# Moving the next tile's RMSNorm and the previous tile's pooling into the head loop of a projection stage

## The chip, the cores and the metric

The kernel runs on all 8 cores of one Trainium2 chip as one program. Two cores share each of the four sequences of the batch, one its first and one its second half. The metric is the device time of the slowest core, in microseconds.

## The reference

A two-layer decoder trunk, x of 4 x 8192 x 1024. What matters here is the beginning of layer 0: an RMSNorm, one input projection of 2048 columns, and what is made of them.

```python
hn = rmsnorm(h, mix_norm[l])                  # x * rsqrt(mean(x^2) + eps) * gain
z = hn @ w_in                                 # 1024 -> 2048
u = z[..., :512]                              # pooling branch, 4 groups of 128
q, k, v = 3 x 512 columns                     # 4 heads
# pooling: for g, w in enumerate((2, 4, 8, 16)):
#   mean of the last w tokens of u_g, minus u_g; then a 128x128 map per group, times a scale
q, k = rope_partial(q), rope_partial(k)
# causal differential attention on q, k, v; [pooled, attention] @ w_out; residual
```

Then come a squared-ReLU MLP, a Conformer convolution module, a second MLP and a final RMSNorm, each in later stages of the kernel.

## The kernel before

The program is a list of operations in Python. `P.add(engine, fn, reads, writes)` appends an operation to the list of its engine and works out, from the names it reads and writes, what it must wait for. Each engine then runs its list in the order of the calls: pe (TensorE), act (ScalarE), dve (VectorE), pool (GpSimd) and sp (the DMA queue). An operation whose inputs are not ready holds up all that stand behind it on its engine. Nothing reorders the lists.

Nine stages follow each other with a barrier between them. Only the first, `phase1`, is touched. It keeps everything with channels on the partitions and tokens along the free axis, and goes through 17 tiles: 8 "pre" tiles (7 of 512 tokens, one of 384), for which only K and V are made, and 9 "loc" tiles (a halo tile of 128 tokens and 8 of 512), for which also Q and the pooling branch are made. Tiles are numbered 0 to 16 here; tile 8 is the halo tile.

For each tile there are two parts.

`stage_a(i)` is the RMSNorm: eight squares on ScalarE (L478), one chain of eight matmuls against a matrix of 1/1024 into PSUM bank 0 (L404), then Ln (L407) and Exp (L410) on ScalarE for the reciprocal root, and eight multiplies on VectorE (L482) that write hn in bf16.

`stage_b(i)` is the projection. For each of four heads h it calls `rope_chunk` for K, with `v_block(h)` between its projection and its rotation, and, in a loc tile, `rope_chunk` for Q with `u_chunk(h)` in between. A projection (L499, L529) is eight matmuls that need all eight pieces of hn. ScalarE evicts the result (L510, L532, L544); a further matmul with a permutation matrix rotates it (L514); VectorE multiplies by cos and sin, t1 (L516) and t2 (L518); GpSimd adds the two (L520). After the heads the stores to KT, V4 and QT are issued by sp. Then, in a loc tile, comes the pooling of the same tile: for each group of window w, log2(w) sums on GpSimd (L582: 1, 2, 3 and 4 of them), the scaled difference on VectorE (L587; in the first full loc tile three small operations more, L591 to L596), a matmul with the 128x128 map into bank 0 (L598) and its eviction by ScalarE (L600). L603 carries the last 16 columns of u to the next tile's buffer, and L605 stores the result.

The loop (L614 to L620) calls, for tile i, `stage_a(i + 1)`, `load_cs(i + 1)`, `load_x(i + 2)` and `stage_b(i)`. So hn of a tile is complete in the queues before the projections of the tile ahead of it start. The GpSimd queue also issues the weight loads at the beginning, each waiting for the one before.

Of the kernel before, what the change touches and what calls it, by code (L numbers as in the profile page):

```python
# [10 lines left out]
AF = mybir.ActivationFunctionType  # L11
ALU = mybir.AluOpType
# [229 lines left out]
def build_program(phases=ALL_PHASES, dump=(), dbg=None):  # L242
    dbg = dbg or {}
    nc = bass.Bass("TRN2", target_bir_lowering=False)
    dr = {}
# [49 lines left out]
    with ExitStack() as stack:  # L295
# [117 lines left out]
        def phase1():  # L413
            with ExitStack() as st:
# [56 lines left out]
                def stage_a(i):  # L471
                    kind, off, n = tiles[i]
                    s = i % 2
                    xs = xt[s]
                    xres = "xt%d" % s
                    hn = hnd[s]
                    for c in range(8):
                        P.add("act", lambda e, c=c: e.activation(out=sq[:, c, :n], in_=xs[:, c, :n], func=AF.Square),  # L478
                              reads=[xres], writes=["sq%d" % c])
                    emit_rstd("n", lambda c: sq[:, c, :n], 8, n, 0, 0, 0, rstd[:, :n], rtmp[:, :n], None, "rstd")  # L480
                    for c in range(8):
                        P.add("dve", lambda e, c=c: e.scalar_tensor_tensor(out=hn[:, c, :n], in0=xs[:, c, :n], scalar=gcol(0, c),  # L482
                                                                           in1=rstd[:, :n], op0=ALU.mult, op1=ALU.mult),
                              reads=[xres, "rstd", "vec"], writes=["hn%d_%d" % (s, c)])

                def stage_b(i):
                    kind, off, n = tiles[i]
                    s = i % 2
                    hn = hnd[s]
# [57 lines left out]
                    for h in range(4):  # L547
                        rope_chunk(1024 + h * 128, krot[s][:, h, :n], "krot%d" % s,
                                   between=(lambda h=h: v_block(h)) if h < nb else None)
                        if is_loc:  # L550
                            rope_chunk(512 + h * 128, qrot[s][:, h, :n], "qrot%d" % s, between=lambda h=h: u_chunk(h))
                    for h in range(4):
                        P.add("sp", lambda e, h=h: e.dma_start(out=dr["KT"][h, :, koff:koff + n], in_=krot[s][:, h, :n]),
                              reads=["krot%d" % s], dma="krot%d" % s)
# [2 lines left out]
                                                              in_=vbuf[:, 0:nb, h * 128:(h + 1) * 128]),  # L557
                              reads=["vbuf"], dma="vbuf")
                    if not is_loc:
                        return  # L560
                    for h in range(4):
                        P.add("sp", lambda e, h=h: e.dma_start(out=dr["QT"][h, :, off:off + n], in_=qrot[s][:, h, :n]),
                              reads=["qrot%d" % s], dma="qrot%d" % s)
                    for g, w in enumerate(POOL_WINDOWS):
                        ug = ures + "_%d" % g
                        lvl = 1
                        k = 0
                        src = None
                        srcres = None
                        while lvl < w:  # L570
                            lo = -(w - 2 * lvl)
                            dst = wk[k % 2]
# [25 lines left out]
                        P.add("pe", lambda e, g=g: e.matmul(psum[:, 0, :n], poolw[:, g, :], pooled[:, g, :n], start=True, stop=True),  # L598
                              reads=["pooled%d" % g, "poolw"], writes=["ps0"])
                        P.add("act", lambda e, g=g: e.activation(out=cata[:, g, :n], in_=psum[:, 0, :n], func=AF.Identity, scale=vcol(VC_PSCALE, g)),  # L600
                              reads=["ps0", "vec"], writes=["cata"])
                    nub = ubuf[1 - us]
                    P.add("dve", lambda e: e.tensor_copy(out=nub[:, :, 0:16], in_=ub[:, :, n:n + 16]),  # L603
                          reads=[ures] + [ures + "_%d" % g for g in range(4)], writes=["ubuf%d" % (1 - us)])
                    P.add("sp", lambda e: e.dma_start(out=dr["catT"].rearrange("(g p) t -> p g t", p=128)[:, 0:4, off:off + n], in_=cata[:, :, :n]),  # L605
                          reads=["cata"], dma="cata")

                nt = len(tiles)
                load_x(0)
                load_cs(0)  # L610
                if nt > 1:
                    load_x(1)
                stage_a(0)
                for i in range(nt):  # L614
                    if i + 1 < nt:
                        stage_a(i + 1)
                        load_cs(i + 1)
                    if i + 2 < nt:
                        load_x(i + 2)
                    stage_b(i)  # L620
                P.barrier()

        def phase2():
# [626 lines left out]
```

How the kernel before makes its waits and increments, by code:

```python
                def body(eng, ops=ops):  # L191
                    waited = {}
                    for op in ops:
                        need = {}
                        for d in op.deps:
                            if d.sem is None:
                                continue
                            k = id(d.sem)
                            if k not in need or need[k][1] < d.val:
                                need[k] = (d.sem, d.val)
                        for k, (sem, val) in need.items():
                            if waited.get(k, 0) < val:
                                eng.wait_ge(sem, val)
                                waited[k] = val
                        if op.fn is None:
                            continue
                        ins = op.fn(eng)
                        if op.is_dma:
                            ins.then_inc(op.sem, 16)
                        elif op.observed:
                            ins.then_inc(op.sem, 1)
```

## Time and profile before

| | us |
|---|---|
| median of the 2 runs | 6891.82 |
| lowest and highest run | 6616.23, 7167.41 |
| the profiled execution | 6621.65 |
| its span on the slowest core | 6620.1 |
| PE busy in it | 5444.7 |
| ScalarE busy | 2766.5 |
| VectorE busy | 1637.4 |
| GpSimd busy | 264.5 |

The profile is of one execution, on the slowest of its cores. Its own time is 6621.65 us, of which 6620.1 lie between the first and the last instruction. PE is TensorE's matmuls. A wait is given as the idle time of an engine just before an instruction, with what released it. The profile's page divides the span into 40 slices of 165.5 us; the first stage is the first four and a half of them.

### The profile page before, as it was taken

Reading aid. Unit: us, or ns where it says so; the run is one execution under the profiler, and the core shown is the slowest. Engines: PE = TensorE matmul, PEld = TensorE weight load, DVE = VectorE, ACT = ScalarE, POOL = GpSimd, SP = SyncE. Lnnn points to the kernel's source line nnn. Section 1 sums busy time; section 2 is a strip of 40 time slices with the busy share of each in tenths; the row PEclk is TensorE's granted clock in tenths of the full one; section 3 lists DMA queues with packets and bytes.
Section 4 is the critical chain, followed back from the end, with each engine's and each line's share of the span. In section 5 each row is a group of like instructions: output and inputs, shape, how many; then the busy total and the mean of one; then the engine's idle time right before and its main releaser. Section 6 shows DMA issues by size and latency. Waiting matters only on the chain.

```text
span 6620.1 us, 72679 instructions; the slowest of 8 cores (6589.5 to 6620.1 us)
## 1 busy us (share of the span) xinstructions
PE 5444.7 (82%) x25784; PEld 2064.2 (31%) x25784; DVE 1637.4 (25%) x2668; ACT 2766.5 (42%) x3418; POOL 264.5 (4%) x280
## 2 busy tenths in 40 slices
PE   4766699989999999997779989967578774998898
PEld 1322222222222222222234444432233331443343
DVE  2433111111111111111422222222422331222333
ACT  2333377777777777775211111122122331111222
POOL 1233200000000000000000000000000000000000
PEclk8877799989989998998889999988799997999999
DMA  6422200000000000002752252221212213423221
GB/s 146 121 86 73 79 5 4 3 31 5 4 30 6 4 3 6 5 4 64 259 140 96 82 137 96 81 85 58 84 39 77 77 54 93 108 96 104 81 96 58
DMA packets 302831, 443.45 MB, mean 67 GB/s; under 512 B 50896, under 2 KB 159376, under 8 KB 301456
## 3 DMA queue, kind: packets, MB, share of 16 engines
q1 hardware_dynamic: 284144, 392.38, 17.9%
q0 software_dynamic: 18336, 46.44, 4.3%
q8 instruction: 215, 3.52, 0.2%
q14 instruction: 136, 1.11, 0.1%
HBM read 327.53 MB, written 157.68 MB: 73 GB/s over the span
## 4 chain that ended last, share of the span: by engine, by line
PE 69%; ACT 12%; DMA 7%; DVE 5%; issue 5%; POOL 1%; ACTq 0%; SPq 0%; DVEq 0%; POOLq 0%
PE psum L896 14%; PE psum L882 12%; PE psum L700 10%; ACT pT_u L685 8%; PE psum L1035 7%; PE psum L674 6%; PE psum L703 6%; PE psum L964 4%; PE psum L499 3%; DMA wdn_u<-w_down 3%; PE psum L1082 2%; PE psum L404 2%; POOL wk_u L582 1%; PE psum L816 1%; PE psum L529 1%
## 5 line engine op out<-in xcount | busy, mean ns | idle before, releaser
L685 ACT ACTIVATE pT_u<-psum,kbias_sb_u 128x1024 bf16<-128x1024 f32 (+1 forms) x1152 | 1192.0, 1041 | 404.3 <-PE psum L703 308.2
L700 PE MATMUL psum<-pT_u,v_u 128*128 128x512 bf16 (+3 forms) x3456 | 1012.2, 377 | 30.4 <-DVE pT_u L688 14.6
L896 PE MATMUL psum<-act_u,wdn_u 128*128 128x512 bf16 (+1 forms) x4352 | 913.6, 372 | 101.7 <-DMA wdn_u<-w_down 53.7
L885 ACT ACTIVATE rl_u<-psum 128x512 f32<-128x512 f32 (+1 forms) x544 | 314.4, 578 | 1463.0 <-PE psum L882 1417.3
L674 PE MATMUL psum<-qt_u,kt_u 64*128 64x512 bf16 (+3 forms) x3456 | 678.6, 374 | 181.6 <-ACT pT_u L685 145.8
L703 PE MATMUL psum<-pT_u,cst_u 128*32 128x512 bf16 (+3 forms) x3456 | 662.9, 380 | 0.0
L685 ACT ACTIVATE pT_u<-psum 128x1024 bf16<-128x1024 f32 (+1 forms) x576 | 548.4, 952 | 147.6 <-PE psum L703 130.6
L896 PEld LDWEIGHTS psum<-act_u,wdn_u 128*128 128x128 bf16 x4352 | 415.1, 98 | 600.2 <-issue 130.0
L882 PE MATMUL psum<-hnb_u,wgB_u 128*128 128x512 bf16 x2048 | 448.5, 381 | 91.1 <-DMA wgB_u<-w_up 74.8
L887 DVE TENSOR_TENSOR act_u<-rl_u 128x512 bf16<-128x512 f32 (+1 forms) x544 | 361.6, 668 | 621.4 <-ACT rl_u L885 621.0
L882 PE MATMUL psum<-hnb_u,wgA_u 128*128 128x512 bf16 (+1 forms) x2304 | 462.4, 363 | 33.0 <-DMA hnb_u<-hn 33.0
L1035 PE MATMUL psum<-gbuf_u,dg_u 128*128 128x512 bf16 x1984 | 432.5, 380 | 46.0 <-DVE dg_u L1010 46.0
L688 DVE TENSOR_TENSOR pT_u<-pT_u,cst_u 128x256 bf16<-128x256 bf16 x132 | 38.6, 292 | 1511.6 <-ACT pT_u L685 1511.6
L703 PEld LDWEIGHTS psum<-pT_u,cst_u 128*32 128x32 bf16 x3456 | 167.1, 94 | 698.5 <-issue 694.9
L899 DVE TENSOR_TENSOR hr_u<-psum,hr_u 128x512 f32<-128x512 f32 (+1 forms) x272 | 181.7, 668 | 810.7 <-PE psum L896 810.7
L674 PEld LDWEIGHTS psum<-qt_u,kt_u 64*128 64x128 bf16 x3456 | 194.0, 93 | 593.0 <-issue 578.3
L700 PEld LDWEIGHTS psum<-pT_u,v_u 128*128 128x128 bf16 x3456 | 201.5, 98 | 433.5 <-issue 417.9
L964 PE MATMUL psum<-hn_u,wgA_u 128*128 128x512 bf16 (+1 forms) x1152 | 254.8, 389 | 72.2 <-DVE hn_u L952 71.2
L882 PEld LDWEIGHTS psum<-hnb_u,wgB_u 128*128 128x128 bf16 x2048 | 201.1, 98 | 336.2 <-issue 97.5
L882 PEld LDWEIGHTS psum<-hnb_u,wgA_u 128*128 128x128 bf16 x2304 | 215.4, 98 | 277.6 <-issue 37.9
L499 PE MATMUL psum<-hn_sb_u,wgA_u 128*128 128x512 bf16 (+2 forms) x1120 | 255.2, 379 | 33.6 <-DMA wgA_u<-w_in 23.1
L1035 PEld LDWEIGHTS psum<-gbuf_u,dg_u 128*128 128x128 bf16 x1984 | 192.8, 97 | 284.6 <-issue 49.2
(117 smaller groups left out, 3247.0 us busy)
## 6 DMA issues: line engine op xcount, KB each, us to landing
hnb_u<-hn SPq DMA_DIRECT2D x32, 1024.0 KB, 12.2
hr_u<-hA SPq DMA_DIRECT2D x16, 2048.0 KB, 10.6
hr_u<-hB SPq DMA_DIRECT2D x16, 2048.0 KB, 10.8
hA<-hr_u SPq DMA_DIRECT2D x16, 2048.0 KB, 7.8
xt_u<-xT_loc SPq DMA_DIRECT2D x8, 2048.0 KB, 10.1
xr_u<-xT_loc SPq DMA_DIRECT2D x8, 2048.0 KB, 10.4
hA<-xr_u SPq DMA_DIRECT2D x8, 2048.0 KB, 9.7
hn<-hno_u SPq DMA_DIRECT2D x16, 1024.0 KB, 5.3
```

Of the source, the lines that this page charges most:

```text
L499: ins = e.matmul(psum[:, bank, :n], win[:, c, ocol:ocol + 128], hn[:, c, :n], start=(c == 0), stop=(c == 7))
L674: P.add("pe", lambda e, m=m, bank=bank: e.matmul(psum[:, bank, c0:n], kt[hs][m * 64:(m + 1) * 64, kb * 128:(kb + 1) * 128], qt[qs][m * 64: ...
L685: P.add("act", lambda e: e.activation(out=pt[:, :, c0:n], in_=psum[:, b0:b0 + 2, c0:n], func=AF.Exp, bias=bias, scale=scale), reads=["ps%d ...
L700: e.matmul(psum[:, 4 + m, c0:n], v4[hs][:, kb, :], pt[:, m, c0:n], start=first, stop=last, skip_group_check=True)
L703: ins = e.matmul(psum[32 * m:32 * m + 32, 6, c0:n], cst[:, ONES, 0:32], pt[:, m, c0:n], start=first, stop=last, skip_group_check=True, til ...
L882: ins = e.matmul(psum[:, bank, :n], wup[:, c, j * 128:(j + 1) * 128], hnb[s_][:, c, :n], start=(c == 0), stop=(c == 7))
L885: P.add("act", lambda e, bank=bank, u=u: e.activation(out=rl[u][:, :n], in_=psum[:, bank, :n], func=AF.Relu), reads=["ps%d" % bank], write ...
L887: P.add("dve", lambda e, j=j, u=u: e.tensor_tensor(out=a_[:, j, :n], in0=rl[u][:, :n], in1=rl[u][:, :n], op=ALU.mult), reads=["rl%d" % u], ...
L896: ins = e.matmul(psum[:, bank, :n], wdn[:, j, oc * 128:(oc + 1) * 128], a_[:, j, :n], start=(j == 0), stop=(j == 15))
L899: P.add("dve", lambda e, oc=oc, bank=bank: e.tensor_tensor(out=hr[s_][:, oc, :n], in0=psum[:, bank, :n], in1=hr[s_][:, oc, :n], op=ALU.add ...
L964: ins = e.matmul(psum[:, bank, :n], pw1[:, k, col:col + 128], hnb[:, k, :n], start=(k == 0), stop=(k == 7))
L1035: ins = e.matmul(psum[:, bank, :n], dg[:, k * 8 + c, :], gbuf[s_][:, c, 2 + k:2 + k + n], start=(k == 0), stop=(k == CONV_K - 1))
```

## The change

`stage_a` no longer adds its operations but returns four closures: `a0` (the squares and the averaging matmuls), `a1` (Ln and Exp), and two that add four of the eight hn multiplies each. The pooling of a tile becomes five closures: one for each group, and one for the store. `stage_b(i, pend_a, pend_p)` pops one closure of each list at the end of each head: those of the next tile's norm, and those of the previous tile's pooling. What is left is added behind `stage_b`. The pooling matmul uses PSUM bank 7, which `u_chunk` also uses, in place of bank 0. The copy of u's last 16 columns moves ahead of the pooling. The number of operations and of DMAs is unchanged.

```diff
-                    for c in range(8):
-                        P.add("act", lambda e, c=c: e.activation(out=sq[:, c, :n], in_=xs[:, c, :n], func=AF.Square), ...
-                    emit_rstd("n", lambda c: sq[:, c, :n], 8, n, 0, 0, 0, rstd[:, :n], rtmp[:, :n], None, "rstd")
-                    for c in range(8):
-                        P.add("dve", ... hn[:, c, :n] ...
-                def stage_b(i):
+                    def a0():
+                        for c in range(8):
+                            P.add("act", lambda e, c=c: e.activation(out=sq[:, c, :n], in_=xs[:, c, :n], func=AF.Square), ...
+                        def mm(e):
+                            for c in range(8):
+                                ins = e.matmul(psum[:, 0, :n], cavg[:, 0, :], sq[:, c, :n], start=(c == 0), stop=(c == 7))
+                            return ins
+                        P.add("pe", mm, reads=["sq%d" % c for c in range(8)] + ["cavg"], writes=["ps0"])
+                    def a1():
+                        P.add("act", ... func=AF.Ln ...
+                        P.add("act", ... func=AF.Exp ...
+                    def hstt(c0):
+                        def f():
+                            for c in range(c0, c0 + 4):
+                                P.add("dve", ... hn[:, c, :n] ...
+                        return f
+                    return [a0, a1, hstt(0), hstt(4)]
+
+                def stage_b(i, pend_a, pend_p):
...
                         if is_loc:
                             rope_chunk(512 + h * 128, qrot[s][:, h, :n], "qrot%d" % s, between=lambda h=h: u_chunk(h))
+                        if pend_a:
+                            pend_a.pop(0)()
+                        if pend_p:
+                            pend_p.pop(0)()
...
-                    for g, w in enumerate(POOL_WINDOWS):
+                    nub = ubuf[1 - us]
+                    P.add("dve", lambda e: e.tensor_copy(out=nub[:, :, 0:16], in_=ub[:, :, n:n + 16]), ...
+                    def pool_group(g, w):
...
-                        P.add("pe", lambda e, g=g: e.matmul(psum[:, 0, :n], poolw[:, g, :], pooled[:, g, :n], start=True, stop=True),
+                        P.add("pe", lambda e, g=g: e.matmul(psum[:, 7, :n], poolw[:, g, :], pooled[:, g, :n], start=True, stop=True),
...
+                    steps = [(lambda g=g, w=w: pool_group(g, w)) for g, w in enumerate(POOL_WINDOWS)]
+                    def fin():
+                        P.add("sp", ... catT ...
+                    steps.append(fin)
+                    return steps
...
-                stage_a(0)
+                for f in stage_a(0):
+                    f()
+                pend_p = []
                 for i in range(nt):
+                    pend_a = []
                     if i + 1 < nt:
-                        stage_a(i + 1)
+                        pend_a = stage_a(i + 1)
                         load_cs(i + 1)
                     if i + 2 < nt:
                         load_x(i + 2)
-                    stage_b(i)
+                    new_p = stage_b(i, pend_a, pend_p)
+                    while pend_a:
+                        pend_a.pop(0)()
+                    while pend_p:
+                        pend_p.pop(0)()
+                    pend_p = new_p
+                while pend_p:
+                    pend_p.pop(0)()
```

## Rows read from the trace of the kernel before

**Rows 1.** Spans of the cores: the slowest one.

```profile
core 5: 6620.1 us, clock 0.918
```

**Rows 2.** Busy us (instructions) of PE, PEld, DVE, ACT, POOL by stretch; clock, DMA share, GB/s.

```profile
359.14:415.96 56.82, 35.49 (x148) 14.78 (x149) 18.95 (x29) 17.77 (x30) 21.23 (x18) 0.80 0.27 84
0.00:747.00 747.00, 448.90 (x1908) 191.09 (x1908) 247.54 (x413) 230.92 (x412) 227.10 (x216) 0.82 0.36 100
```

**Rows 3.** PE by line and shape, 60 to 746: busy, mean ns; idle before.

```profile
L404 PE MATMUL psum<-sq_u,cavg_u 128*128 128x512 bf16 x104 | 44.9, 610 | 71.6 <-ACT sq_u L478 71.6
...
L598 PE MATMUL psum<-pooled_u,poolw_u 128*128 128x512 bf16 x32 | 18.3, 572 | 128.0 <-DVE pooled_u L587 73.9 <-DVE ubuf_u L603 42.9 <-DVE pooled_u L596 11.2
...
L598 PE MATMUL psum<-pooled_u,poolw_u 128*128 128x128 bf16 x4 | 1.0, 254 | 7.5 <-DVE pooled_u L587 4.9 <-DVE ubuf_u L603 2.5
```

**Rows 4.** PE in order of time, a loc tile: start, us; idle before in brackets.

```profile
377.86 1.89 PE L499 MATMUL psum<-hn_sb_u,wgA_u 128*128 128x512 bf16 x8
...
385.20 1.89 PE L499 MATMUL psum<-hn_sb_u,wgA_u 128*128 128x512 bf16 x8
...
392.32 0.38 PE L514 MATMUL psum<-qkb_u,cst_u 128*128 128x512 bf16 x1
...
415.96 3.57 PE L404 MATMUL psum<-sq_u,cavg_u 128*128 128x512 bf16 x8 [5.08 <-ACT sq_u L478]
```

**Rows 5.** PE in order of time: first matmuls of tiles and of norms.

```profile
72.21 3.57 PE L499 MATMUL psum<-hn_sb_u,wgA_u 128*128 128x512 bf16 x8 [23.09 <-DMA wgA_u<-w_in]
...
102.54 3.57 PE L499 MATMUL psum<-hn_sb_u,wgA_u 128*128 128x512 bf16 x8 [5.61 <-DVE t_u L516]
...
134.08 1.89 PE L499 MATMUL psum<-hn_sb_u,wgA_u 128*128 128x512 bf16 x8
...
177.79 3.02 PE L404 MATMUL psum<-sq_u,cavg_u 128*128 128x512 bf16 x8 [4.77 <-ACT sq_u L478]
...
223.72 2.72 PE L404 MATMUL psum<-sq_u,cavg_u 128*128 128x384 bf16 x8 [3.92 <-ACT sq_u L478]
226.24 3.55 PE L499 MATMUL psum<-hn_sb_u,wgA_u 128*128 128x512 bf16 x8
...
245.39 1.46 PE L499 MATMUL psum<-hn_sb_u,wgA_u 128*128 128x384 bf16 x8
...
268.30 3.57 PE L404 MATMUL psum<-sq_u,cavg_u 128*128 128x512 bf16 x8 [8.56 <-ACT sq_u L478]
271.66 1.06 PE L499 MATMUL psum<-hn_sb_u,wgA_u 128*128 128x128 bf16 x8
...
304.88 1.89 PE L499 MATMUL psum<-hn_sb_u,wgA_u 128*128 128x512 bf16 x8
```

**Rows 6.** PE in order of time: the last tile's first projection and its pooling.

```profile
695.76 3.62 PE L499 MATMUL psum<-hn_sb_u,wgA_u 128*128 128x512 bf16 x8
...
731.89 0.59 PE L598 MATMUL psum<-pooled_u,poolw_u 128*128 128x512 bf16 x1 [4.20 <-DVE pooled_u L587]
...
745.27 0.59 PE L598 MATMUL psum<-pooled_u,poolw_u 128*128 128x512 bf16 x1 [5.35 <-DVE ubuf_u L603]
```

**Rows 7.** GpSimd in order of time.

```profile
103.19 2.94 POOL L520 TENSOR_TENSOR krot_u<-t_u 128x512 bf16<-128x512 f32 x2 [0.66 <-DVE t_u L518]
...
393.70 1.26 POOL L520 TENSOR_TENSOR qrot_u<-t_u 128x512 bf16<-128x512 f32 x1 [2.41 <-DVE t_u L518]
...
398.15 1.04 POOL L582 TENSOR_TENSOR wk_u<-wk_u 128x512 f32<-128x512 f32 x1
399.33 1.56 POOL L582 TENSOR_TENSOR wk_u<-ubuf_u 128x518 f32<-128x518 f32 x1
```

**Rows 8.** VectorE in order of time.

```profile
104.10 6.55 DVE L482 SCALAR_TENSOR_TENSOR hn_sb_u<-xt_u,vecs_u,rstd_u 128x512 bf16<-128x512 f32 x8
...
135.91 5.39 DVE L482 SCALAR_TENSOR_TENSOR hn_sb_u<-xt_u,vecs_u,rstd_u 128x512 bf16<-128x512 f32 x8 [13.06 <-ACT rstd_u L410]
...
392.81 0.69 DVE L518 TENSOR_TENSOR t_u<-psum,cs_u 128x512 f32<-128x512 f32 x1 [0.56 <-PE psum L514]
```

More of the change, by code:

```diff
@@ L476, in stage_a @@
                     hn = hnd[s]
-                    for c in range(8):
-                        P.add("act", lambda e, c=c: e.activation(out=sq[:, c, :n], in_=xs[:, c, :n], func=AF.Square),
-                              reads=[xres], writes=["sq%d" % c])
-                    emit_rstd("n", lambda c: sq[:, c, :n], 8, n, 0, 0, 0, rstd[:, :n], rtmp[:, :n], None, "rstd")
-                    for c in range(8):
-                        P.add("dve", lambda e, c=c: e.scalar_tensor_tensor(out=hn[:, c, :n], in0=xs[:, c, :n], scalar=gcol(0, c),
-                                                                           in1=rstd[:, :n], op0=ALU.mult, op1=ALU.mult),
-                              reads=[xres, "rstd", "vec"], writes=["hn%d_%d" % (s, c)])
@@ L486, in stage_b @@
-                def stage_b(i):
+                    def a0():
+                        for c in range(8):
+                            P.add("act", lambda e, c=c: e.activation(out=sq[:, c, :n], in_=xs[:, c, :n], func=AF.Square),
+                                  reads=[xres], writes=["sq%d" % c])
+                        def mm(e):
+                            ins = None
+                            for c in range(8):
+                                ins = e.matmul(psum[:, 0, :n], cavg[:, 0, :], sq[:, c, :n], start=(c == 0), stop=(c == 7))
+                            return ins
+                        P.add("pe", mm, reads=["sq%d" % c for c in range(8)] + ["cavg"], writes=["ps0"])
@@ new lines, in a1 @@
+                    def a1():
+                        P.add("act", lambda e: e.activation(out=rtmp[:, :n], in_=psum[:, 0, :n], func=AF.Ln, bias=epsb[:, 0:1], scale=1.0),
+                              reads=["ps0", "epsb"], writes=["rstd_t"])
+                        P.add("act", lambda e: e.activation(out=rstd[:, :n], in_=rtmp[:, :n], func=AF.Exp, scale=-0.5),
+                              reads=["rstd_t"], writes=["rstd"])
+                    def hstt(c0):
+                        def f():
+                            for c in range(c0, c0 + 4):
+                                P.add("dve", lambda e, c=c: e.scalar_tensor_tensor(out=hn[:, c, :n], in0=xs[:, c, :n], scalar=gcol(0, c),
+                                                                                   in1=rstd[:, :n], op0=ALU.mult, op1=ALU.mult),
+                                      reads=[xres, "rstd", "vec"], writes=["hn%d_%d" % (s, c)])
+                        return f
@@ L559, in stage_b @@
                     if not is_loc:
-                        return
+                        return []
                     for h in range(4):
@@ L563, in stage_b @@
                               reads=["qrot%d" % s], dma="qrot%d" % s)
-                    for g, w in enumerate(POOL_WINDOWS):
+                    nub = ubuf[1 - us]
+                    P.add("dve", lambda e: e.tensor_copy(out=nub[:, :, 0:16], in_=ub[:, :, n:n + 16]),
+                          reads=[ures] + [ures + "_%d" % g for g in range(4)], writes=["ubuf%d" % (1 - us)])
+                    def pool_group(g, w):
                         ug = ures + "_%d" % g
@@ L597, in stage_b @@
                                   reads=["ptmp0", "ptmp1"], writes=["pooled%d" % g])
-                        P.add("pe", lambda e, g=g: e.matmul(psum[:, 0, :n], poolw[:, g, :], pooled[:, g, :n], start=True, stop=True),
[L599 to L606, printed above, removed]
+                        P.add("pe", lambda e, g=g: e.matmul(psum[:, 7, :n], poolw[:, g, :], pooled[:, g, :n], start=True, stop=True),
+                              reads=["pooled%d" % g, "poolw"], writes=["ps7"])
+                        P.add("act", lambda e, g=g: e.activation(out=cata[:, g, :n], in_=psum[:, 7, :n], func=AF.Identity, scale=vcol(VC_PSCALE, g)),
+                              reads=["ps7", "vec"], writes=["cata"])
+                    steps = [(lambda g=g, w=w: pool_group(g, w)) for g, w in enumerate(POOL_WINDOWS)]
+                    def fin():
+                        P.add("sp", lambda e: e.dma_start(out=dr["catT"].rearrange("(g p) t -> p g t", p=128)[:, 0:4, off:off + n], in_=cata[:, :, :n]),
+                              reads=["cata"], dma="cata")
+                    steps.append(fin)
+                    return steps
                 nt = len(tiles)
```

## The prediction

> **What bounds the kernel now.** I first read the spans of the cores, to know what a stretch of one core is worth [rows 1]: the slowest core took 6620.1 us. The diff touches only the first stage, so next I read busy time by stretch [rows 2]. The stage ends at about 747 us, and TensorE (PE) is busy for 449 of them, more than any other engine. One full local tile takes 56.82 us, with PE busy for 35.5; no other engine is busy for more than 21.23. So each has room, and the question is what PE waits for. The table by line and shape [rows 3] tells: between 60 and 746 us it waits 71.6 us ahead of the norm's averaging matmuls, L404, for ScalarE's squares, and 128.0 + 7.5 us ahead of the pooling matmuls, L598. Together 207 us. That is the pot out of which the change could pay.
>
> The order of PE in time [rows 4] shows where these waits lie. A head step (K, V, rotation, Q, u, rotation) takes 385.20 - 377.86 = 7.34 us at full clock, four of them 29.4 us. The last ends at 392.5; then nothing but pooling and the next norm's squares until 415.96.
>
> **What decides the change.** An engine takes its instructions in program order, and program order is the order of the P.add calls. The change moves calls in groups, and each group holds a whole chain. `a0` adds eight squares and, at once, the matmuls that need all eight. `pool_group` adds the window sums (GpSimd), the pooled difference (VectorE) and at once the matmul that needs it. So PE comes to a moved matmul right after a head's last rotation, and stands there while the chain runs; the next head's projections are queued behind it. The chain cannot have begun earlier, because the sums stand behind that same head's q rotation add on GpSimd, which waits for VectorE's t2, which waits for the rotation matmul. The work is interleaved, but hardly overlapped.
>
> **One steady local tile, after (tiles 10 to 15, six of them).**
> - Projections: 4 x 7.34 = 29.4.
> - Head 0 with `a0`: the squares start behind u's eviction, as they start behind v's eviction in the tiles before the local ones, where the wait ahead of 177.79 is 4.77 [rows 5]. It stays. The averaging matmuls follow at half clock, about 3.4 (3.57 at 268.30 [rows 5]); 0.3 for the clock's return and 0.25 for pooling matmul 0, whose chain (about 4 us) fits under the squares: 8.7.
> - Heads 1 to 3: the wait for group 0 behind the last rotation is 4.20 today [rows 6] (t2, q's add of 1.26, one sum of 1.04, the difference of 0.69 [rows 7]). Each further sum adds 1.18, the spacing at 398.15 and 399.33 [rows 7]; groups 1, 2, 3 have 2, 3, 4 sums. Waits of 5.4 + 6.6 + 7.8 = 19.8. The matmuls themselves 3 x 0.25 = 0.75.
> - VectorE against GpSimd: four hn multiplies now run in each of heads 2 and 3 while GpSimd makes its adds. One sum that met one VectorE operation took 1.56 (with its neighbours at 1.04), so lost 0.52; two rotation adds that met two hn multiplies took 2.94 where 2.53 is normal, and eight multiplies 6.55 against 5.39 [rows 7, 8]. That is 0.2 to 0.5 per multiply; I take 0.35 x 8 = 2.8. Bounds 0 (all of it in VectorE's slack) and 5.4 (eight multiplies of 0.67 in full).
> - Clock: after each wait of this length PE resumes at half clock. The first eight projection matmuls take 3.57 (at 72.21, 102.54) instead of 1.89, and after 223.72 the low clock held for the 2.72 and 3.55 of two groups [rows 5]. So a resumption costs 1.5 to 2.9; I take 2.0. Three new ones: 6.0.
> Sum 67.4, against 56.8 before: +10.6 a tile, +64 for six. The old tile paid the fixed part of the pooling chain (4.20) once and then let GpSimd run ahead, one group behind the other; the new one pays it after every head.
>
> The Trainium skill, page "SBUF — State Buffer", section "Who interferes with whom", speaks against the change: a VectorE instruction with two SBUF inputs and a GpSimd instruction that reads SBUF exclude each other, and the second one blocks in full. The 1.56 us sum agrees in kind. Taken in full it would make the term 5.4 in place of 2.8 and the whole forecast 18 us longer.
>
> **Other local tiles.** Tile 9 pools the narrow halo tile: its waits, all 7.5 us today [rows 3], I put at 12.9 for heads 1 to 3 (fixed part 3.2, 0.54 a sum; bounds 7.5 and 19.8). 29.4 + 8.7 + 12.9 + 0.4 + 2.8 + 6.0 = 60.2 against 57.6: +2.6. The four small fix-ups of the first real tile, 1.3 us, move on to the next tile's account: +1.3 there. Tile 16 has no next norm: 29.4 + head 0 (4.2 + 0.25 + 2.0) + 19.8 + 0.75 + 4.0 = 60.4; its own pooling then follows, as today, but without the q add in front: 1.3 + (745.27 - 731.89) + 0.6 = 15.3 [rows 6]. 75.7 against 745.86 - 695.76 = 50.1: +25.6.
>
> **The tiles that only make K and V.** Before, hn of the next tile was made by VectorE early in this tile's projections. Now its last four multiplies stand behind the last head's t2, and the next tile's first matmul needs all eight: t2 ends 1.0 to 1.3 us after the last rotation (392.81 is 0.5 after it [rows 8], and the four multiplies of head 2 push it), then 4 x 0.67, then 0.5 lost to GpSimd: a new wait of 4.6 at every tile boundary (bounds 3.8 and 5.5), and one more resumption at half clock, 2.0. In the local tiles this wait is hidden under that for pooling group 3 (7.8); here nothing hides it. A full tile: four heads 14.7 + 4.77 + 3.4 + 0.3 + 4.6 + 2.0 = 29.7, against (226.24 - 134.08)/4 = 23.04 today [rows 5].
> - Tile 0: GpSimd's first adds come only after its weight issues, and VectorE is held with them; that covers the 8.2 us of tile 1's norm, hidden today in the wait for the first weights. Today VectorE's multiplies start at 104.10 behind the last t2 [rows 8]. Now one pair t1, t2 (1.2) falls between the two fours: 104.1 - 1.2 + 6.5 + 1.2 = 110.6 for the start of tile 1, against 102.54: +8.1.
> - Tile 1: 29.6 against 31.5, since today's waits there for its x load; the later squares find it landed. -2.0.
> - Tiles 2 to 5: 4 x 6.65 = +26.6. Tile 6, whose successor is 384 wide: 14.7 + 3.9 (the wait at 223.72) + 3.0 + 3.9 + 2.0 = 27.5 against 19.15: +8.3.
> - Tile 7: 11.0 for its narrower heads, 2.7 for the halo's norm, 2.2 for its hn: 15.9 against 26.3, for the squares of the first local tile move behind the halo tile's first head, and with them today's 8.56 wait for a load (268.30): -10.4. Tile 8 (halo): 16.8 + 8.2 + 3.7 + 2.0 = 30.7 against 304.88 - 271.66 = 33.2 with its own pooling in it: -2.5.
> Together +28.1.
>
> The loads and stores are the same DMAs. The x and cos/sin loads are queued as before ahead of the stores of the current tile and are needed later than today, so I cost them at nothing; the V stores of a tile must land before the next tile's first v eviction, which comes 10 us behind the last rotation, where one of today's tiles waits; up to 1 us for each of 8 tiles in the range. The switch of the pooling matmul from bank 0 to bank 7 costs nothing: u's eviction is long done.
>
> **Sum.** 28.1 + 2.6 + 64 + 1.3 + 25.6 = 121.6 us more. The profiled execution took 6621.65 us: 6743 us, 1.8% slower. (The median of the two runs shown, 6891.82, lies between that time's like, 6616.23, and one of 7167.41; I forecast the like of the first.)
>
> **The rivals.**
> - Exclusion in full, or a slower return of the clock. For: 2.72 + 3.55 at low clock behind 223.72. About 32 resumptions (8 early, 24 in tiles 9 to 16) x 0.9 = +29, and +18 for exclusion: 6761 to 6790. If the clock stayed low through a whole head step of 7.34, each of the 32 would cost 5.3 more, 6910; against it stand the starts at 72.21 and 102.54, where it was back after eight matmuls.
> - Cheaper waits: no loss between VectorE and GpSimd (-20) and the clock kept in the shorter of the new waits, say half of the 32 (-32): 6690. For: after waits of about 2 us it is kept; against: the 3.92 wait ahead of 223.72 lost it.
> - The other side, real overlap. If PE did not stand at the moved matmuls, because the chains had run during the head step before, a local tile would be 29.4 + 1.7 + 0.9 = 32.0 (-24.8 each, seven) and an early one 16.4 (-6.6 each, eight): about 6395. It decides as soon as a chain begins 7.3 us, one head step, before its matmul stands in the queue. Here both are added by the same call, and today's PE waits at exactly such places; I see no way to it.
> - The change does nothing: old and new waits cancel. The squares' wait does (4.77 either way); the pooling waits would have to stay at 16 a tile. 6622.
>
> **How the numbers follow.** Chances: forecast (6715 to 6770) 0.5; exclusion or slow clock (6760 to 6910) 0.22; cheaper waits (6660 to 6715) 0.17; cancelling 0.07; overlap 0.04. Two per cent, about what a measurement of this kernel can tell from no change, is 132 us, so 6754 is the bound, within the upper part of my forecast: slower 0.4, same 0.56, faster 0.04. Range 6680 to 6810.
>
> **What would show it.** The first stage ending at 868 instead of 747, all else unchanged in length. Local tiles of 67 us. In PE's order, four waits a tile, of 4.8, 5.4, 7 and 9, the last three ahead of the pooling matmul; waits of 4 to 5 us ahead of a K projection, released by hn_sb, in the early tiles, half clock behind them. It is wrong if PE's waits at the pooling matmuls total less than the 135 us of today, or if K projections start without a wait.

## The result

| | before | after |
|---|---|---|
| median of all executions, us | 6956.8 (10) | 7118.99 (13) |
| lowest, us | 6616.23 | 6765.53 |
| median core of a die that kept its clock, us | 6601 to 6617 | 6746 to 6772 |
| ratio | | 1.025, 95% interval 1.0204 to 1.0297 |

The kernel became slower by 2.5% (2.3% by the lowest executions, 149 us). In many executions of either kernel one or both dies (cores 0 to 3, cores 4 to 7) had a lower granted clock and took 3 to 9% longer, so whole times below are those of the median core of a die that kept its clock.

The forecast was 6743 us, 121 us more, with 0.56 on "within 2%". The sign, the place and the mechanism were right. The size was about 30 us short, which put the result on the other side of the 2% line.

The page of the changed kernel has its loss where it was expected: the first stage reaches into the sixth slice of the span (slices of 173.6 us here), where before it ended in the fifth (165.5 us). GpSimd, whose busy share reaches a tenth in the first stage alone, shows it; the second view is that of before.

```profile
PE   3665679999998999997679989867588766998998
...
POOL 1123310000000000000000000000000000000000
PEclk8877869989998998998889999978799988887888
```

```profile
POOL 1233200000000000000000000000000000000000
```

A second trace of the changed kernel is the one that the rest of this section reads. Busy time by stretch (PE, PEld, DVE, ACT, POOL; clock, DMA share, GB/s), the first stage and all behind it, first before, then after, each on its core 6:

```profile
0.00:749.16 749.16, 447.44 (x1908) 190.86 (x1909) 247.69 (x415) 230.92 (x412) 227.08 (x216) 0.82 0.36 104
749.16:6589.50 5840.34, 4991.87 (x23876) 1873.86 (x23876) 1389.25 (x2253) 2535.47 (x3006) 37.39 (x64) 0.93 0.21 63
```

```profile
0.00:903.80 903.80, 498.17 (x1908) 202.16 (x1909) 298.65 (x415) 229.15 (x412) 246.91 (x216) 0.81 0.30 86
903.80:6746.50 5842.70, 4983.89 (x23876) 1871.41 (x23876) 1390.36 (x2253) 2537.20 (x3006) 37.40 (x64) 0.93 0.21 63
```

The first stage is 154.6 us longer, the rest 2.4 us. With the same instruction counts PE is busy for 51 us more (matmuls at half clock), VectorE for 51 more and GpSimd for 20 more (they hold each other up, as an experiment below shows). One steady local tile of the changed kernel, PE in order of time:

```profile
554.25 3.34 PE L486 MATMUL psum<-sq_u,cavg_u 128*128 128x512 bf16 x8 [4.77 <-ACT sq_u L480]
557.38 0.63 PE L625 MATMUL psum<-pooled_u,poolw_u 128*128 128x512 bf16 x1
...
570.88 0.59 PE L625 MATMUL psum<-pooled_u,poolw_u 128*128 128x512 bf16 x1 [5.50 <-DVE pooled_u L614]
571.26 3.62 PE L518 MATMUL psum<-hn_sb_u,wgA_u 128*128 128x512 bf16 x8
...
588.61 0.58 PE L625 MATMUL psum<-pooled_u,poolw_u 128*128 128x512 bf16 x1 [7.99 <-DVE pooled_u L614]
588.99 3.42 PE L518 MATMUL psum<-hn_sb_u,wgA_u 128*128 128x512 bf16 x8
...
607.45 0.58 PE L625 MATMUL psum<-pooled_u,poolw_u 128*128 128x512 bf16 x1 [9.43 <-DVE ubuf_u L588]
607.83 3.62 PE L518 MATMUL psum<-hn_sb_u,wgA_u 128*128 128x512 bf16 x8
```

Four waits, 4.77, 5.50, 7.99 and 9.43 us, where [rows 4, 6] show one block of pooling waits and one for the squares. The tile takes 68.2 us (554.25 to 622.44), against 56.82 [rows 2]. Behind each pooling wait eight projection matmuls run at half clock (3.4 to 3.6 instead of 1.89); behind the wait for the squares the eight averaging matmuls do (3.34). In the early tiles a wait appeared that before has not: the first K projection stands for hn.

```profile
202.81 3.57 PE L518 MATMUL psum<-hn_sb_u,wgA_u 128*128 128x512 bf16 x8 [5.79 <-DVE hn_sb_u L499]
213.15 3.57 PE L486 MATMUL psum<-sq_u,cavg_u 128*128 128x512 bf16 x8 [4.77 <-ACT sq_u L480]
233.52 3.57 PE L518 MATMUL psum<-hn_sb_u,wgA_u 128*128 128x512 bf16 x8 [5.79 <-DVE hn_sb_u L499]
```

The period is 30.71 us, against 23.04 [rows 5]. PE's waits by line and shape, 60 to 900 us:

```profile
L518 PE MATMUL psum<-hn_sb_u,wgA_u 128*128 128x512 bf16 x992 | 283.2, 443 | 88.9 <-DVE hn_sb_u L499 44.4 <-DMA wgA_u<-w_in 40.1 <-DVE ubuf_u L588 4.3
...
L486 PE MATMUL psum<-sq_u,cavg_u 128*128 128x512 bf16 x112 | 48.3, 610 | 66.4 <-ACT sq_u L480 66.4
...
L625 PE MATMUL psum<-pooled_u,poolw_u 128*128 128x512 bf16 x32 | 18.6, 580 | 176.5 <-DVE pooled_u L614 102.0 <-DVE ubuf_u L588 57.0 <-DVE pooled_u L623 14.4
```

Against [rows 3]: ahead of the pooling matmuls 176.5 for 128.0 (and 15.8 for 7.5 at the narrow ones of the halo tile), ahead of the averaging 66.4 for 71.6, and 44.4 for hn, new.

### The profile page after: what moved, and what is told of

The parts are those of the page before. It is cut to its first block, busy times and chain, and to the rows that moved or that the text cites. A ratio compares the mean times of both kernels' runs of the same rounds, so it can differ in the third digit from the quotient of the medians.

```text
span 6945.3 us, 72464 instructions; the slowest of 8 cores (6768.9 to 6945.3 us)
## 1 busy us (share of the span) xinstructions
PE 5686.5 (82%) x25784; PEld 2119.1 (31%) x25784; DVE 1689.1 (24%) x2668; ACT 2766.5 (40%) x3418; POOL 284.5 (4%) x280
## 4 chain that ended last, share of the span: by engine, by line
PE 71%; ACT 11%; DMA 6%; DVE 6%; issue 5%; POOL 1%; ACTq 0%; DVEq 0%; SPq 0%; POOLq 0%
PE psum L935 14%; PE psum L921 12%; PE psum L739 9%; ACT pT_u L724 8%; PE psum L713 6%; PE psum L1074 6%; PE psum L742 6%; PE psum L518 4%; PE psum L1003 4%; DMA wdn_u<-w_down 3%; PE psum L1121 2%; PE psum L548 2%; POOL wk_u L609 1%; PE psum L855 1%; PE psum L404 1%
## 5 line engine op out<-in xcount | busy, mean ns | idle before, releaser
L935 PE MATMUL psum<-act_u,wdn_u 128*128 128x512 bf16 (+1 forms) x4352 | 994.3, 395 | 92.8 <-DVE act_u L926 47.6
L935 PEld LDWEIGHTS psum<-act_u,wdn_u 128*128 128x128 bf16 x4352 | 433.8, 103 | 653.3 <-issue 382.8
L921 PE MATMUL psum<-hnb_u,wgB_u 128*128 128x512 bf16 x2048 | 533.2, 432 | 90.9 <-DMA wgB_u<-w_up 74.8
L518 PE MATMUL psum<-hn_sb_u,wgA_u 128*128 128x512 bf16 (+2 forms) x1120 | 307.4, 433 | 98.6 <-DVE hn_sb_u L499 51.2
L921 PEld LDWEIGHTS psum<-hnb_u,wgB_u 128*128 128x128 bf16 x2048 | 221.0, 108 | 400.7 <-issue 372.4
L921 PEld LDWEIGHTS psum<-hnb_u,wgA_u 128*128 128x128 bf16 x2304 | 215.8, 98 | 277.8 <-issue 38.9
```

The costliest lines, as they stand in the source:

```text
L518: ins = e.matmul(psum[:, bank, :n], win[:, c, ocol:ocol + 128], hn[:, c, :n], start=(c == 0), stop=(c == 7))
L921: ins = e.matmul(psum[:, bank, :n], wup[:, c, j * 128:(j + 1) * 128], hnb[s_][:, c, :n], start=(c == 0), stop=(c == 7))
L935: ins = e.matmul(psum[:, bank, :n], wdn[:, j, oc * 128:(oc + 1) * 128], a_[:, j, :n], start=(j == 0), stop=(j == 15))
```

## The experiments

The theory: a moved matmul stands in PE's queue right behind a head, with its whole chain still to run, so interleaving turns one pipelined block of waits into four waits, each with its fixed part and a stretch at half clock behind it; VectorE and GpSimd hold each other up on top; and hn comes late. The rivals: it is the norm's move alone, or the pooling's alone; the clock or the exclusion costs nothing. Times are the median core's, as in the table above; the difference is to the kernel before, whose middle value is 6609, and good to 1 or 2 us. The last column is the start of the second stage's first matmul, on one core; between cores of one execution it differs by up to 12 us (749.16 and 761.11 in the kernel before).

| kernel | us | difference | first stage ends |
|---|---|---|---|
| before | 6601 to 6617 | | 749 |
| changed, again | 6758 to 6770 | +153 | 903 |
| pooling moved only | 6726 to 6742 | +124 | 871 |
| norm moved only | 6683 to 6693 | +80 | 828 |
| changed, root in PSUM | 6719 to 6736 | +118 | 869 |
| changed, hn early | 6766 to 6789 | +167 | |
| the same, two V buffers | 6706 to 6713 | +100 | 857 |
| changed, PE kept busy | 6682 to 6695 | +81 | 837 |
| pooling split | 6490 to 6502 | -112 | 640 |
| all split | 6510 to 6529 | -90 | |
| all split, two V buffers | 6448 to 6458 | -158 | 604 |
| the same again | 6442 to 6458 | -158 | 599 |
| the same, root in PSUM | 6466 to 6475 | -139 | 614 |

**The changed kernel again.**

> The changed kernel again, to have its trace beside the others of this chip. Both theories: about 147 us above the kernel before (6764 against 6617). In the trace the first stage should end 125 to 150 us later than before, and the later stages should be of equal length.

The whole is as expected, 153 us more. The stage is 154.6 us longer, a little over the 125 to 150 expected, and the later stages are of equal length.

**One half of the change at a time.** Pooling moved only:

```diff
-                        pend_a = stage_a(i + 1)
+                        for f in stage_a(i + 1):
+                            f()
```

> The changed kernel, but the next tile's RMSNorm is added ahead of the tile's projections, as before; only the pooling is moved. Theory (each moved matmul waits for its own chain, whose fixed part of about 4.2 us is now paid after every head): waits of 4.2, 5.5, 6.6 and 8.1 us ahead of the pooling matmuls of a local tile, 69 us a tile against 56.8, the early tiles as before; about +105 us on the kernel before. Rival (the pooling costs the same wherever it stands, and the loss is the norm's move): within 20 us of the kernel before.

Norm moved only:

```diff
-                    pend_p = new_p
+                    for f in new_p:
+                        f()
+                    pend_p = []
```

> The changed kernel, but each tile's pooling is added right behind its own projections, as before; only the RMSNorm is moved. Theory: the wait ahead of each early tile's first K projection stays (5.8 us) with half clock behind it, +7 a tile, and the local tiles are about 59.4 us against 56.8: +40 in the early tiles and +18 in the local ones, about +60 us on the kernel before. Rival (the norm's move is free, since its squares wait in either place): within 10 us of it.

Both rivals fall: each half costs by itself, +124 (ratio 1.025, with an interval of 1.0105 to 1.0404, so that this ratio alone says no more than the sign) and +80. Both were dearer than expected, 105 and 60. With only the pooling moved, the four waits and the squares' wait all stand in the tile, PE in order of time:

```profile
568.89 3.57 PE L486 MATMUL psum<-sq_u,cavg_u 128*128 128x512 bf16 x8 [5.08 <-ACT sq_u L480]
...
585.47 0.58 PE L625 MATMUL psum<-pooled_u,poolw_u 128*128 128x512 bf16 x1 [5.06 <-DVE pooled_u L614]
...
601.22 0.59 PE L625 MATMUL psum<-pooled_u,poolw_u 128*128 128x512 bf16 x1 [5.50 <-DVE pooled_u L614]
...
617.06 0.59 PE L625 MATMUL psum<-pooled_u,poolw_u 128*128 128x512 bf16 x1 [6.63 <-DVE pooled_u L614]
...
634.96 0.59 PE L625 MATMUL psum<-pooled_u,poolw_u 128*128 128x512 bf16 x1 [8.08 <-DVE ubuf_u L588]
640.63 3.57 PE L486 MATMUL psum<-sq_u,cavg_u 128*128 128x512 bf16 x8 [5.08 <-ACT sq_u L480]
```

71.7 us a tile. These are the chain's lengths without hn multiplies in the way: 5.50, 6.63, 8.08, as forecast (5.4, 6.6, 7.8). The two halves sum to 204, the whole is 153. Together, group 0 hides under the squares; alone it waits 5.06 us a tile, with half clock behind it, which over seven tiles is about the difference.

With only the norm moved, a local tile is 59.4 us, as expected. Both kernels also have the other two edits of the change, the pooling matmul in bank 7 and the earlier copy of u's last columns. They cost nothing there: groups 1 to 3 wait 2.64, 3.55 and 5.28 us, against 2.75, 3.54 and 5.34 before, and only group 0, which meets the late hn multiplies, waits longer (6.19 against 4.21).

**The reciprocal root in PSUM.** Then each hn multiply has one input in SBUF.

```diff
-                        P.add("act", lambda e: e.activation(out=rstd[:, :n], in_=rtmp[:, :n], func=AF.Exp, scale=-0.5),
+                        P.add("act", lambda e: e.activation(out=psum[:, 0, :n], in_=rtmp[:, :n], func=AF.Exp, scale=-0.5),
...
-                                                                                   in1=rstd[:, :n], op0=ALU.mult, op1=ALU.mult),
+                                                                                   in1=psum[:, 0, :n], op0=ALU.mult, op1=ALU.mult),
```

The averaging matmuls, which write the same bank, now also wait for the multiplies of the tile before.

> The changed kernel, but the reciprocal root is written by ScalarE into PSUM bank 0 and read from there by the hn multiplies, which then have one SBUF input instead of two. Theory (VectorE's multiplies and GpSimd's adds hold each other up when both read SBUF): four multiplies take 2.7 us again instead of 5.3, the waits ahead of pooling matmuls 2 and 3 fall from 8.0 and 9.4 to 6.6 and 8.1, and the wait ahead of the early tiles' K projection from 5.8 to about 4.5: about 30 us less than the changed kernel. Rival (no exclusion, VectorE's multiplies are late for another reason, such as semaphore waits): no difference.

35 us less, as expected. VectorE by line and shape, the changed kernel, then this one:

```profile
L499 DVE SCALAR_TENSOR_TENSOR hn_sb_u<-xt_u,vecs_u,rstd_u 128x512 bf16<-128x512 f32 x112 | 122.9, 1157 | 0.0
```

```profile
L499 DVE SCALAR_TENSOR_TENSOR hn_sb_u<-xt_u,vecs_u,psum 128x512 bf16<-128x512 f32 x112 | 76.0, 742 | 0.0
```

A multiply takes 742 ns instead of 1157 with only the place of one input changed. It is not that PSUM is read faster: with both inputs in SBUF and GpSimd at rest, eight took 5.39 us in the kernel before [rows 8], 674 ns each. The waits follow:

```profile
563.70 0.58 PE L625 MATMUL psum<-pooled_u,poolw_u 128*128 128x512 bf16 x1 [6.64 <-DVE pooled_u L614]
581.77 0.58 PE L625 MATMUL psum<-pooled_u,poolw_u 128*128 128x512 bf16 x1 [8.09 <-DVE ubuf_u L588]
```

7.99 and 9.43 became 6.64 and 8.09: 2.7 us a tile, where the forecast had 2.8. In the early tiles the wait for hn fell from 5.79 to 3.74, more than expected. This is the exclusion of which the Trainium skill tells on its page "SBUF — State Buffer", section "Who interferes with whom"; the trace agrees in kind. But neither side was blocked for the whole of the other's work, which would have been 5.4 us a tile, where 2.7 were measured.

**hn early, and then two V buffers.**

```diff
-                    return [a0, a1, hstt(0), hstt(4)]
+                    def a1h():
+                        a1()
+                        hstt(0)()
+                        hstt(4)()
+                    return [a0, a1h]
```

> The changed kernel, but all eight hn multiplies are added one step earlier, right behind Ln and Exp at the end of head 1. Theory: hn is complete before the next tile's first K projection, whose wait of 5.8 us in the early tiles goes, and the half clock behind it: 7 us a tile less, about 50 us less than the changed kernel; the local tiles keep their length, as the lost time between VectorE and GpSimd only moves to head 1. Rival (the wait is the price of the last head's own chain, not of the multiplies): no difference.

The expectation failed: nothing was gained, and the whole is some 14 us more. The rival had the size nearly right and the reason wrong, for the wait for hn was gone; a longer one stood ahead of the averaging matmuls. PE with the wait and with a projection of the same tile, then ScalarE:

```profile
208.46 3.55 PE L486 MATMUL psum<-sq_u,cavg_u 128*128 128x512 bf16 x8 [9.15 <-ACT sq_u L480]
...
216.30 2.27 PE L523 MATMUL psum<-hn_sb_u,wgA_u 128*128 128x512 bf16 x8
```

```profile
203.57 0.60 ACT L556 ACTIVATE vbuf_u<-psum 128x512 bf16<-128x512 f32 x1 [5.93 <-DMA V<-vbuf_u]
204.07 4.25 ACT L480 ACTIVATE sq_u<-xt_u 128x512 bf16<-128x512 f32 x8
```

ScalarE stands 5.93 us at the first V eviction, since the only V buffer is still being stored, and the squares stand behind it. This core ran its projections at 2.27 us instead of 1.89. On core 4 of the same execution, where they took 1.89, the waits are 7.01 and 10.65 us and the tile is 30.8 us: as long as in the changed kernel, 30.71, whose wait for hn gave the store the time it needed. To settle it, the V buffer was doubled:

```diff
-                vbuf = sb(st, "vbuf", [128, 4, 512], BF16)
+                vbufs = [sb(st, "vbuf%d" % i, [128, 4, 512], BF16) for i in range(2)]
...
+                    vbuf = vbufs[s]
```

Here s is i % 2, so that tiles take turns.

> The kernel with hn early, and besides two buffers for V instead of one, so that a tile's first V eviction need not wait for the stores of the tile before. Theory (with the wait for hn gone, ScalarE stood 5.9 us at the V eviction for the V store, and the squares and the averaging matmuls behind it: 9.15 us of wait for PE in place of 5.8 + 4.8): the wait ahead of the averaging matmuls is 4.8 again and the early tiles are 23 to 24 us; 60 to 75 us less than the changed kernel, which the hn move alone did not give. Rival (the move costs something of its own in the local tiles, and the V store is only the engine named last): 20 us less than the kernel with hn early, or nothing.

Now the early tiles have the squares' wait alone:

```profile
181.03 3.44 PE L486 MATMUL psum<-sq_u,cavg_u 128*128 128x512 bf16 x8 [4.77 <-ACT sq_u L480]
196.35 1.89 PE L524 MATMUL psum<-hn_sb_u,wgA_u 128*128 128x512 bf16 x8 [0.87 <-DVE t_u L541]
204.95 3.43 PE L486 MATMUL psum<-sq_u,cavg_u 128*128 128x512 bf16 x8 [4.77 <-ACT sq_u L480]
```

23.9 us a tile, and 53 us less than the changed kernel, a little under the 60 to 75 expected. In the local tiles all eight multiplies now meet GpSimd in head 1: pooling group 1 waits 9.88 instead of 5.50, groups 2 and 3 wait 6.64 and 8.07 instead of 7.99 and 9.43, 1.7 us more in sum. So late hn costs about 50 us, but only once the V store is out of the way. The second buffer cannot have brought them by itself: two buffers in the otherwise unchanged changed kernel were not run, but its ScalarE waits for the V store once, for 4.3 us.

**PE kept busy in the waits.** Matmuls that nobody reads, ahead of each matmul that waits:

```diff
+                    def warm(k):
+                        def mm(e):
+                            ins = None
+                            for j in range(k):
+                                ins = e.matmul(psum[:, 0, :], cst[:, PERM, :], win[:, j % 8, 0:512], start=True, stop=True)
+                            return ins
+                        if i > 1:
+                            P.add("pe", mm, reads=["cst", wres], writes=["ps0"])
...
+                        warm(18)
...
+                            if c0 == 4 and kind == "pre":
+                                warm(22)
...
+                        kw = {1: 22, 2: 32, 3: 38}.get(g, 0)
...
+                        if kw and i < nt - 1 and n == 512:
+                            P.add("pe", mmw, reads=["cst", wres], writes=["ps0"])
```

`mmw` is the same loop for `kw` matmuls. The norms of the first two tiles and the pooling of the halo tile and of the last tile have none.

> The changed kernel with matmuls added whose result nobody reads, queued ahead of the matmuls that wait (18 ahead of the averaging, 22, 32 and 38 ahead of pooling matmuls 1 to 3, 22 at the end of an early tile), so that PE is busy for 80 to 90% of each wait. Nothing else is changed. Theory (each wait is followed by 1.5 to 2.5 us lost to half clock): about 8 us a local tile and 4 us an early tile less, 60 to 90 us less than the changed kernel. Rival (the clock costs nothing worth naming, the waits are the whole loss): no difference, or some us more for matmuls that overrun the wait.

Some 70 us less, with 1046 matmuls more. Group 2 of a local tile:

```profile
542.20 7.07 PE L642 MATMUL psum<-wgA_u,cst_u 128*128 128x512 bf16 x32
550.36 0.38 PE L646 MATMUL psum<-pooled_u,poolw_u 128*128 128x512 bf16 x1 [1.09 <-DVE pooled_u L626]
550.57 1.89 PE L530 MATMUL psum<-hn_sb_u,wgA_u 128*128 128x512 bf16 x8
```

The chain is as long as ever (8.2 us from the last rotation, 541.98 + 0.2, to the pooling matmul at 550.36; in the changed kernel 588.61 less 580.24 + 0.2, also 8.2), but the projection behind it runs at full clock, 1.89 for 3.42. The local tile is 60.75 us instead of 68.2. So the low clock behind the waits is worth some 70 us, against a loss of 153. Part of these 70 the kernel before pays as well, behind its own waits; that part was not measured apart.

**The chain a head ahead.** The pooling's sums and difference at the end of one head, its matmul and eviction at the end of the next; the norm as before:

```diff
+                    def pstep(g):
+                        def f():
+                            if g > 0:
+                                pool_mm(g - 1)
+                            if g < 4:
+                                pool_group(g, POOL_WINDOWS[g])
+                        return f
+                    steps = [pstep(g) for g in range(5)]
```

The first step is taken ahead of head 0. The pooling matmul is back in bank 0.

> Only the pooling is moved, and each group is split: its sums and difference are added at the end of one head, its matmul and eviction at the end of the next. The RMSNorm is as before. Theory (a moved matmul costs nothing once its chain is a head step ahead of it in the queues): no wait of over 1 us ahead of a pooling matmul, local tiles of 39 us against 56.8, about 6485 us, 130 less than the kernel before. Rival (GpSimd, with 21 us of adds a tile, or its sharing with VectorE holds PE up in another place): 50 us a tile or more, less than 50 us gained.

The pooling matmuls with only the pooling moved, then with it split as well:

```profile
L625 PE MATMUL psum<-pooled_u,poolw_u 128*128 128x512 bf16 x32 | 18.7, 585 | 191.8 <-DVE pooled_u L614 120.9 <-DVE ubuf_u L588 49.3 <-DVE pooled_u L623 18.2
```

```profile
L627 PE MATMUL psum<-pooled_u,poolw_u 128*128 128x512 bf16 x32 | 12.9, 403 | 27.3 <-DVE pooled_u L614 17.3 <-ACT cata_u L629 7.4 <-DVE pooled_u L623 2.6
```

27.3 us of waits for 191.8, tiles of 41.8 us (39 expected, and the last group still waits 1.2 to 1.5 us), 112 us less than before (130 expected); the ratio to before is 0.9821, interval 0.9792 to 0.9849. This is the theory's strongest test: the same operations on the same engines, interleaved in the same loop, gain or lose by whether the matmul stands a head behind its chain. The bank, which differs between the two, is not the reason: the 191.8 us are waits for VectorE's results, none for the bank.

**The norm too.** The squares spread over heads 0 and 1, the averaging behind head 2's K projection (slot 0), the multiplies at that head's middle and end (slots B and D; A to D are the places behind V, behind K's rotation, behind u and at the head's end), and the first K projection waiting for each piece of hn by itself:

```diff
+                            for q, key in enumerate([(hh, sl) for hh in (0, 1) for sl in "ABCD"]):
+                                slots.setdefault(key, []).append(lambda q=q: squares(q, q + 1))
...
+                        slots.setdefault((2, "0"), []).append(cavg_ln)
+                        slots.setdefault((2, "B"), []).append(lambda: hns(0))
+                        slots.setdefault((2, "D" if is_loc else "B"), []).append(lambda: hns(4))
```

> Pooling split as in the run before, and the RMSNorm spread too: the squares one or two at a time behind the evictions of heads 0 and 1, the averaging matmuls behind head 2's K projection, the multiplies in heads 2 and 3, and the first K projection's eight matmuls each waiting for its own piece of hn. Theory: local tiles of 33 us, early tiles of 18, about 6430 us, 190 less than the kernel before. Rival (ScalarE's queue delays the evictions and with them PE): the gain over the run before stays under 20 us.

90 less than before, but 22 more than the kernel with only the pooling split. The expectation failed and the rival held: ScalarE's queue was in the way. What held it was the V store again (94.9 us of its waits, up to 7.7 each, on a core that ran its early projections at 2.27 us instead of 1.89). Hence the next two runs of one kernel, and a last variant:

> The kernel with everything split, and two buffers for V. Theory (its early tiles lost 7.4 us each to the V store, 95 us of ScalarE's wait in all, of which PE felt 4.9 at head 1's rotation): early tiles of 18 to 20 us, about 55 us less than without, near 6460, and below the kernel with only the pooling split. Rival (PE is held by the clock or by GpSimd there): no more than 15 us less.

> The kernel with everything split and two V buffers once more, in more rounds, against the kernel before. Theory: about 6465 us against 6617, a ratio of 0.975 to 0.98. Rival (its advantage over the kernel with only the pooling split, ratio 0.982, is the scatter of runs): 0.982 or above.

> The same, with the reciprocal root in PSUM, so that the multiplies do not exclude GpSimd's adds, and the pooling matmul in bank 7 behind the head's K part. Theory: VectorE and GpSimd have slack there by now, so the exclusion costs PE little: 0 to 10 us less than the run before. Rival (it costs PE as much as in the changed kernel): 25 to 35 us less.

With two V buffers the early tiles take 19.8 us and the whole is 6442 to 6458 in both, about 158 less than before and some 45 less than with the pooling alone split. The lowest executions are 6461.67 and 6618.62, a ratio of 0.976, without an interval. The local tiles take 38.5, not the 33 hoped for: the last group's matmul waits 3.7 us. The likely reason is that all eight multiplies now meet GpSimd (four of them take 3.74 and four 5.35 us). The root in PSUM, meant to cure this, came out 20 us worse, where both theory and rival had a gain. It had also moved the pooling matmul to bank 7 behind K, where PE waited 38.9 us in all for its eviction, in turn held by the store of cata (53.2 us); so it does not test the exclusion alone, and that stays open here.

## Where the prediction was right and where not

- **The mechanism** was right: PE's four waits, the pooling chain's fixed part paid after each head, hn late, the x loads no longer waited for. PE's waits at the pooling matmuls, said to be 135 us or more, were 192. What failed is the sum, in the terms that follow. Group waits of 5.5, 6.6 and 8.1 without the multiplies were forecast as 5.4, 6.6, 7.8; the exclusion 2.7 as 2.8; a steady local tile 68.2 as 67.4.
- **The sum: tile 15.** It was counted as a steady tile of 56.8 us before. It is shorter: tile 16's projections start at 695.76 [rows 6], those of tile 15, on the same core 5, at the row below, and 48.7 us lie between, for the norm of tile 16 is done ahead of tile 15's projections and tile 16 has no next norm ahead of its own. On core 6 it is 48.1 before against 68.3 after: 20.1 us of loss where the sum has 10.6. This was a plain error of working, not of theory. With 48.7 in place of 56.8 the forecast would have been 6751, 3 us under the 2% line.

```profile
647.11 3.04 PE L499 MATMUL psum<-hn_sb_u,wgA_u 128*128 128x512 bf16 x8
```

- **The early tiles** were forecast at +28.1 and cost +44.6 (first full local tile's start 342.41 against 297.78 on core 6). Mis-sized terms: the new wait, 5.8 for 4.6, since 0.5 was put down for the loss to GpSimd and it is 2.05 (with the root in PSUM the wait was 3.74). Both groups of four multiplies stand in that chain, and each takes 3.7 us, not 2.7. Tile 7, put at 15.9, took 22.5, since its half clock (4.6 us) was forgotten. Tile 1's wait in the kernel before was 3 us shorter on core 6 than on the core read. The first weights came 2.6 us later in this trace. Against these the halo tile, put at 30.7, took 27.3.

```profile
229.64 3.73 DVE L499 SCALAR_TENSOR_TENSOR hn_sb_u<-xt_u,vecs_u,rstd_u 128x512 bf16<-128x512 f32 x4
```

- **The last tile and its pooling**: +29.4 for +25.6.
- Together they turn the 121.6 of the sum into the 154.3 measured on core 6 (end of the last pooling matmul 890.46 against 736.12): early tiles +16.5, tile 15 +9.5, last tile and its pooling +3.8, the other local tiles +2.9. The term for the clock, 2.0 per resumption, held: behind the three pooling waits shown above the projections lose 1.5 to 2.4 us each.
- **The V store** was named, and bounded at 1 us a tile. In the changed kernel that was right (one wait of 4.3 on core 6); but the bound held only under the cover of the wait for hn, and I had not priced it without: 6.9 us a tile, from 30.8 with one buffer to 23.9 with two.
- **The chances.** Cheaper waits, cancelling and overlap all fell. Overlap, put at 0.04, was possible, as the split kernels show, but by another order of the calls.

## What to carry to other kernels

In engines that keep their order, interleaving means: the matmul that consumes goes at least one compute step behind the chain that produces. Moving a chain and its consumer together into a busy loop pays the chain's whole latency at every place, and on TensorE the low clock behind it. Before a wait is taken away, look for what it covers: here the store of a buffer, which then had to be doubled.

## What had not been expected of the hardware

- VectorE multiplies with both inputs in SBUF and GpSimd adds beside them lengthened each other: four multiplies 5.3 us instead of 2.7, the adds 1.63 and 1.49 instead of 1.26 and 1.04. The lines are of the changed kernel: VectorE in group 2, then GpSimd in group 1, where no multiply runs, and in group 2. In the early tiles, where each four meet one add, they took 3.7 us. With one input in PSUM a multiply took 742 ns on average and four beside the adds 2.71 us, and the waits for groups 2 and 3 were 1.35 us shorter each.

```profile
581.33 5.32 DVE L499 SCALAR_TENSOR_TENSOR hn_sb_u<-xt_u,vecs_u,rstd_u 128x512 bf16<-128x512 f32 x4
```

```profile
566.38 1.26 POOL L539 TENSOR_TENSOR qrot_u<-t_u 128x512 bf16<-128x512 f32 x1 [2.40 <-DVE t_u L537]
567.60 1.04 POOL L609 TENSOR_TENSOR wk_u<-ubuf_u 128x514 f32<-128x514 f32 x1
...
581.56 1.63 POOL L539 TENSOR_TENSOR qrot_u<-t_u 128x512 bf16<-128x512 f32 x1 [2.41 <-DVE t_u L537]
583.15 1.49 POOL L609 TENSOR_TENSOR wk_u<-ubuf_u 128x518 f32<-128x518 f32 x1
```

- Filling PE's waits with matmuls that nobody reads made the kernel 70 us faster than leaving PE idle, for the projections that followed ran at full clock (1.89 us for eight, against 3.4 to 3.6).
